# The output stage in two passes over pairs of tiles, with seven block products for each large product

**Trace summary.** How to read it: one execution, slowest core, us unless ns; L and a number is a source line. 1 busy time by engine, 2 the same in 40 slices (tenths; PEclk the granted TensorE clock), 3 DMA queues, 4 the chain that set the end, 5 groups by cost and what they waited for, 6 DMA issues and landing times. The chain is left out here.

```text
span 2567.7 us, 37923 instructions
## 1 busy us (share of the span) xinstructions
PE 2472.8 (96%) x13620; PEld 2158.5 (84%) x13620; DVE 1701.1 (66%) x3215; ACT 1196.3 (47%) x2438; POOL 380.1 (15%) x226
## 2 busy tenths in 40 slices
PE   6999999999999999999999999979999999999997
PEld 4779888888889888899999998867888888888886
DVE  7887788868886888388888886884343434343434
ACT  4343434343434443288888887973232323232322
POOL 0100000000000000000000000132535353535351
PEclk9999999999999999999999998989999999999998
DMA  3655265535653564666665547976444545444440
GB/s 128 210 158 159 101 206 168 160 111 191 183 138 129 188 178 123 200 201 201 209 197 181 171 135 258 323 221 133 120 116 119 116 119 116 118 117 120 115 110 25
DMA packets 352693, 402.52 MB, mean 157 GB/s; under 512 B 83856, under 2 KB 257056, under 8 KB 346784
## 3 DMA queue, kind: packets, MB, share of 16 engines
q1 hardware_dynamic: 348544, 390.34, 51.4%
q0 software_dynamic: 4000, 10.25, 1.2%
HBM read 265.50 MB, written 136.07 MB: 156 GB/s over the span
## 5 line engine op out<-in xcount | busy, mean ns | idle before, releaser
L1655 DVE TENSOR_TENSOR y_lo<-y_raw,y_hi 128x1024 fp32r<-128x1024 f32 x32 | 39.2, 1225 | 390.0 <-ACT y_hi L1152 390.0
L939 POOL DMA_DIRECT2D yb_d<-y_b x32 | 20.4, 637 | 1582.7 <-ACT y_b L1194 1573.5
L1555 DVE CUSTOM_DVE_ANT_0 prob<-psum,bias 128x640 f32<-128x640 f32 (+4 forms) x256 | 199.1, 778 | 74.8 <-issue 74.2
L1123 ACT ACTIVATE prob<-prob,small 128x640 f32<-128x640 f32 (+4 forms) x256 | 203.9, 797 | 62.1 <-DVE small L1555 62.1
L994 ACT ACTIVATE wop_hi<-w_raw 128x512 fp32r<-128x512 f32 x272 | 165.4, 622 | 132.8 <-DVE w_raw L1293 104.4
L1757 PE MATMUL psum<-xs_lo_b,wop_hi 128*128 128x512 f32 x528 | 206.2, 391 | 0.0
L1757 PE MATMUL psum<-wo_hi,y_hi 128*128 128x512 f32 x512 | 203.5, 397 | 2.2 <-DVE wo_lo L1650 1.5
L1571 DVE TENSOR_TENSOR pt_lo<-psum,pt_hi 128x640 fp32r<-128x640 f32 (+4 forms) x256 | 199.2, 778 | 4.1 <-ACT pt_hi L1132 4.1
L1757 PE MATMUL psum<-wo_lo,y_hi 128*128 128x512 f32 x512 | 200.5, 392 | 0.0
L1757 PE MATMUL psum<-wo_hi,y_lo 128*128 128x512 f32 x512 | 200.4, 391 | 0.0
L1757 PE MATMUL psum<-wg_hi,hT_hi 128*128 128x512 f32 x512 | 199.4, 390 | 0.0
(11 more groups left out here) (213 smaller groups left out, 6461.0 us busy)
## 6 DMA issues: line engine op xcount, KB each, us to landing
w_raw<-in_w_blocks SPq DMA_DIRECT2D x152, 256.0 KB, 4.2
qk_d<-stage_out SPq DMA_DIRECT2D x72, 512.0 KB, 4.5
v_d<-stage_out SPq DMA_DIRECT2D x64, 320.0 KB, 2.3
bq_d<-stage_out SPq DMA_DIRECT2D x64, 256.0 KB, 3.9
g_d<-stage_out SPq DMA_DIRECT2D x64, 256.0 KB, 2.3
ya_d<-y_a SPq DMA_DIRECT2D x128, 128.0 KB, 2.5
bq<-bq_d SPq DMA_DIRECT2D x32, 512.0 KB, 5.5
y_two<-ya_d SPq DMA_DIRECT2D x32, 512.0 KB, 4.7
```

What stands on the lines that cost most here:

```text
L939: pool.dma_start(yb_d[pair * P:pair * P + 4 * HEAD, t0:t0 + 4 * CHUNK].rearrange("(h d) t -> d h t", d=HEAD), y_b[y_rows(d), d % 2, :, :]) ...
L1123: act.activation(prob[:, r, NBW - n * P:NBW], prob[:, r, NBW - n * P:NBW], ACT.Exp, bias=a_low(r), scale=-1.0, accum_out=a_sum[:, s, t:t + ...
L1555: dve.tensor_tensor_reduce(out=prob[:, r, NBW - n * P:NBW].rearrange("p (a b) -> p a b", a=2), in0=psum[:, 0:2, 0:n * P // 2], in1=bias[:, ...
L1655: dve.tensor_tensor(y_lo[:, :, :], y_raw[:, s, :, :], y_hi[:, :, :].bitcast(f32), ALU.subtract).then_inc(y_split, 1)
```

**Starting point.**

| what | value |
|---|---|
| time, median of 3 runs | 2572.09 us (2567.99 to 2572.98) |
| span of the profiled execution | 2567.7 us |
| TensorE busy (matmuls) | 2472.8 us, 96% |
| VectorE busy | 1701.1 us, 66% |
| ScalarE busy | 1196.3 us, 47% |
| GpSimd busy | 380.1 us, 15% |
| HBM traffic | 265.50 MB read, 136.07 MB written |

**Reference program.**

```python
# SEQ 4096, D_MODEL 1024, p: 4096 x 256
ya = chunk_relbias_attention(...) * silu(ag)
yb = sliding_window_sink_gqa(...) * silu(bg)
mix = concatenate([ya, yb], -1) @ w_out          # 4096x1024 @ 1024x1024
h = DN_ALPHA * x + mix
h = h + sigmoid(h @ w_ple_gate) * (p @ w_ple_proj)   # 1024x1024, 256x1024
out = layer_norm(h, ln_g, ln_b)
```

**Patch.** The output stage becomes two passes over 16 pairs of tiles (256 rows). The first pass computes `h = alpha x + mix` for a pair and stores it to DRAM (`h_d`); the second loads it, transposes it, multiplies by the gate weights, adds the embedding and normalizes. In each pass the 256x1024 by 1024x1024 product is seven products of a 256-row pair's half blocks (128x512 by 512x512, 12 matmuls of 512 columns each), of which four take sums and differences of blocks on the left, made by VectorE, and four take them on the right, made once by GpSimd during attention A and kept in DRAM (`tw_d`). Partial results are joined in PSUM or by VectorE. The embedding of a pair is four quarter products of six matmuls behind the seventh gate product. The pair's loop is written out instead of a hardware loop.

```diff
+            for w in range(2):                 # gpsimd, once
+                for k in range(4):
+                    ... loads of two row strips
+                    pool.tensor_tensor(t3, b22, b12, ALU.subtract).then_inc(t_mixed, 1)
+                    pool.tensor_tensor(b12, b12, b11, ALU.subtract).then_inc(t_mixed, 1)
+                    pool.tensor_tensor(b22, b22, b12, ALU.subtract).then_inc(t_mixed, 1)
+                    pool.tensor_tensor(b21, b21, b22, ALU.subtract).then_inc(t_mixed, 1)
+                    pool.dma_start(tw_d[w, :, k].rearrange("n p c -> p n c"), tmix[:, 1:5, :])
...
+            def load_two(q):      # 128 x 8 x 256, and load_g, load_r, load_rows of the same size
+                sp.dma_start(two[:, :, :], ya_d[:, :, :, :, columns(q)]...)
+            def store_rows(q):
+                sp.wait_ge(h_part, BLOCKS * (q + 1))
+                sp.dma_start(h_d[q * PT:q * PT + PT, :]..., h[:, h_slot(q), :, :])
...
+            for q in range(PAIRS_C):            # sync, first pass
+                if q > 0:
+                    store_rows(q - 1)
+                if q + 2 < PAIRS_C:
+                    sp.wait_ge(blk_split, BLOCKS * (q + 1))
+                    load_g(q + 2)
+                if q + 3 < PAIRS_C:
+                    sp.wait_ge(y_ready, 2 * (q + 2))
+                    load_yb(q + 3)
+                if q + 2 < PAIRS_C:
+                    if q > 0:
+                        sp.wait_ge(h_stored[h_slot(q - 1)], 16 * h_turn(q - 1))
+                    load_rows(x, q + 2, q + 2)
+                if q + 3 < PAIRS_C:
+                    sp.wait_ge(g_scaled, q + 3)
+                    load_r(q + 3)
+                    sp.wait_ge(y_ready, 2 * (q + 2) + 1)
+                    load_two(q + 3)
...
+                if q == PAIRS_C - 1:
+                    for i in range(BLOCKS):
+                        sp.wait_ge(prodc_done, block_count(q, i))
+                        load_c_block(1, i)
...
+            for q in range(1, PAIRS_C):         # gpsimd, first pass
+                scale_gate(q)                   # g <- g * r, 128 x 2048
+                join(q)                         # two <- two + two, 128 x 1024
+                gate_y(q)                       # g <- g * y, twice 128 x 1024
...
+            def mix_blocks(done, a11, a12, a21, a22):      # vector, 128 x 512 each
+                dve.tensor_tensor(s1, a21, a22, ALU.add).then_inc(mixed_done, 1)
+                dve.tensor_tensor(s2, s1, a11, ALU.subtract).then_inc(mixed_done, 1)
+                dve.tensor_tensor(s3, a11, a21, ALU.subtract).then_inc(mixed_done, 1)
+                dve.tensor_tensor(s4, a12, s2, ALU.subtract).then_inc(mixed_done, 1)
...
-            def product(bank, l_hi, l_lo, r_hi, r_lo, kts, split0=None):
-                for n in range(2):
-                    for k in range(kts):
-                        mm(dst, l_hi[:, k, :], r_hi[:, k, cols], k == 0, False)
-                        mm(dst, l_hi[:, k, :], r_lo[:, k, cols], False, False)
-                        last = mm(dst, l_lo[:, k, :], r_hi[:, k, cols], False, k == kts - 1)
...
+            def c_product(bank, q, i, start):
+                pe.wait_ge(blk_split, block_count(q, i))
+                for k in range(4):
+                    bh, bl, wh, wl = blk_hi[i][:, k, :], blk_lo[i][:, k, :], c_hi[i][:, k, :], c_lo[i][:, k, :]
+                    for n, (b, w) in enumerate(((bh, wh), (bh, wl), (bl, wh))):
+                        last = pe.matmul(psum[:, bank, :], b, w, start=start and k + n == 0, ...)
+                last.then_inc(prodc_done, 1)
...
-            with pe.Fori(0, 5) as it:
-                for i in range(6):
-                    t = 6 * it + i
-                    ple(t, i % 2)
-                    gate(t)
-                    transpose_h(t + 1, (i + 1) % 3)
-                    mix(t + 2)
+            for q in range(PAIRS_C):            # tensor, first pass
+                for i in range(BLOCKS):
+                    if q == 0:
+                        pe.wait_ge(c_split, 2 * (i + 1))
+                    ...
+                    c_product(3 * (q % 2) + BANK[i], q, i, i in (0, 1, 5))
+                    if q == PAIRS_C - 1 and i >= 3:
+                        transpose_block(0, i - 3)
+            for n in range(PAIRS_C):            # second pass
+                for i in range(BLOCKS):
+                    ...
+                    c_product(BANK[i], q, i, i in (0, 1, 5))
+                    if i < 3:
+                        transpose_block(n, i + 4)       # four transposes
+                    elif n + 1 < PAIRS_C:
+                        transpose_block(n + 1, i - 3)
+                for o in range(4):
+                    ple(n, o)                           # six matmuls
```

More of the change, by code:

```diff
@@ new lines, in build @@
+        WSHAPE, BSHAPE = [P, 4, H], [P, 4, P]
+        c_hi05 = sb("c_hi05", [P, 6, 4, H], f32r)
+        sb("gap0", [P, 128])
+        raw3 = under("raw3", WSHAPE)
+        c_lo3 = sb("c_lo3", WSHAPE, f32r)
+        mixed02 = sb("mixed02", [P, 3, 4, P])
+        sb("gap1", [P, 384])
+        c_hi6 = sb("c_hi6", WSHAPE, f32r)
+        blk_hi01, blk_lo01 = (sb(n, [P, 2, 4, P], f32r) for n in ("blk_hi01", "blk_lo01"))
+        sb("gap2", [P, 128])
+        raw4 = under("raw4", WSHAPE)
+        c_lo4 = sb("c_lo4", WSHAPE, f32r)
@@ new lines, in build @@
+        mixed3 = sb("mixed3", BSHAPE)
+        p_raw = under("p_raw", [P, 2, 2, PT])
+        yb_0 = sb("yb_0", [P, 4, PT])
+        sb("gap3", [P, 384])
+        raw5 = under("raw5", WSHAPE)
+        c_lo5 = sb("c_lo5", WSHAPE, f32r)
+        raw6 = under("raw6", WSHAPE)
+        c_lo6 = sb("c_lo6", WSHAPE, f32r)
+        blk_hi26, blk_lo26 = (sb(n, [P, 5, 4, P], f32r) for n in ("blk_hi26", "blk_lo26"))
+        h = sb("h", [P, 3, 2, D_MODEL])
+        gated_sb = under("gated_sb", [P, 2, D_MODEL])
@@ new lines, in build @@
+        g_1 = sb("g_1", [P, KT, PT])
+        p_hi = under("p_hi", [P, 2, PT], f32r)
+        with ExitStack() as over:
+            over.enter_context(nc.sbuf_tensor("p_hi_under", [P, 2, PT], f32r))
+            p_lo = over.enter_context(nc.sbuf_tensor("p_lo", [P, 2, PT], f32r))
+        yb_1 = sb("yb_1", [P, 4, PT])
+        m5 = sb("m5", [P, H])
+        sb("gap4", [P, 256])
+        raw02 = under("raw02", [P, 3, 4, H])
+        c_lo02 = sb("c_lo02", [P, 3, 4, H], f32r)
+        wp_hi = under("wp_hi", [P, 2, D_MODEL], f32r)
@@ new lines, in build @@
+        two = sb("two", [P, KT, PT])
+        lng = under("lng", [P, D_MODEL])
+        with ExitStack() as over:
+            over.enter_context(nc.sbuf_tensor("lng_under", [P, D_MODEL], f32))
+            lnb = over.enter_context(nc.sbuf_tensor("lnb", [P, D_MODEL], f32))
+        g_0 = sb("g_0", [P, KT, PT])
+        wp_raw = under("wp_raw", [P, 2, D_MODEL])
+        wp_lo = under("wp_lo", [P, 2, D_MODEL], f32r)
+        r_c = sb("r_c", [P, KT, PT])
+        stage.close()
+        g_c, yb = (g_0, g_1), (yb_0, yb_1)
@@ new lines, in build @@
+        c_hi = [c_hi05[:, i] for i in range(6)] + [c_hi6[:, :, :]]
+        c_lo = [c_lo02[:, i] for i in range(3)] + [t[:, :, :] for t in (c_lo3, c_lo4, c_lo5, c_lo6)]
+        c_raw = [raw02[:, i] for i in range(3)] + [t[:, :, :] for t in (raw3, raw4, raw5, raw6)]
+        blk_hi = [blk_hi01[:, i] for i in range(2)] + [blk_hi26[:, i] for i in range(5)]
+        blk_lo = [blk_lo01[:, i] for i in range(2)] + [blk_lo26[:, i] for i in range(5)]
+        mixed = [mixed02[:, i] for i in range(3)] + [mixed3[:, :, :]]
@@ new lines, in build @@
+        h_loaded, h_stored = ([sem(f"h_{n}{i}") for i in range(3)] for n in ("loaded", "stored"))
+        mixed_done, blk_hi_done, blk_split = sem("mixed_done"), sem("blk_hi_done"), sem("blk_split")
+        prodc_done, h_part, m5_done = sem("prodc_done"), sem("h_part"), sem("m5_done")
+        hT_done = sem("hT_done")
+        snapc_done, gate_sum, sig_done = sem("snapc_done"), sem("gate_sum"), sem("sig_done")
+        wp_loaded, wp_hi_done, wp_split = sem("wp_loaded"), sem("wp_hi_done"), sem("wp_split")
@@ L779, in store_recip_b, with load_c_block @@
                                  ).then_inc(brecip_stored, 16)
[L781 to L793, removed]
+            def load_c_block(w, i):
+                if i in (0, 3, 5):
+                    r0, c0 = {0: (0, 0), 3: (H, H), 5: (H, 0)}[i]
+                    src = (w_out, w_gate)[w][r0:r0 + H, c0:c0 + H].rearrange("(k p) c -> p k c", p=P)
+                else:
+                    src = tw_d[w, {1: 0, 6: 1, 2: 2, 4: 3}[i]].rearrange("k p c -> p k c")
+                sp.dma_start(c_raw[i], src).then_inc(c_loaded[i], 16)
@@ L809, in _ @@
-            for step in range(B_ALL + B_DRAIN):
+            block_steps = [step for step in range(5 * B_ALL // 8, B_ALL) if step % 4 in (1, 2)][:5]
+            for step in range(B_ALL):
                 group, since = step // GROUP, step % GROUP
@@ L844, in _ @@
+                if step == 3 * GROUP + 10:
```

(339 more changed lines are left out.)

558 lines of the change are left out of this document (247 added, 311 removed).

**Predicted.** The prediction took TensorE to bound the output stage: 2572 us, less about 62 us over 16 pairs, plus 6 us for start, change between passes and tail, gives 2516, taken as 2514 us, range 2499 to 2540.

**Outcome.** New time over old: 1.0472, so slower.

The kernel took 2693.88 us (median of 4, 2691.87 to 2697.26) against 2572.53 us before: ratio 1.0472, 95% interval 1.0457 to 1.0487. The forecast was 2514 us, 2499 to 2540. The profiled execution took 2692.92 us.

A forecast was written before the change was run, and what follows sets the result against it.

The forecast's parts named there:

- Both fit: Output stage: VectorE's 11 of 19.6 us, then 21 of 28 us, and GpSimd's 12 of the first 19.6 fit beside TensorE.
- the term for TensorE: First pass, output stage: TensorE takes some 19.6 us a pair, at 0.227 us a matmul.
- base of 2572: Whole kernel: the 2572 us before the change, from which the forecast took 62 us and to which it added 6.
- The tail: After the last embedding product: two tiles are normalized, not one, about 4 us over the earlier 13 us.
- The way to slower: First pass: transfers at 236 GB/s make a pair 24.5 us instead of 19.6, returning 78 us, 2592 us; chance of slower 0.06.
- the gain of 3.85: Output stage, per pair: 5.45 us from 24 fewer matmuls, less 1.3 us for 12 transposes and 0.3 us for switching.

**Why the prediction was wrong.**

**Main cause.** In the first pass a pair of tiles took 30.0 us where 19.6 were forecast. The load of the scale factors r reads eight rows for 64 partitions at once and moves at 84 GB/s for 12 us; the load of y (`two`), the store of h and the load of the gate g, issued behind it in the same queue, need 13 us more; GpSimd scales g for 4.6 us, and only then is the next r issued. With r read from distinct rows, same bytes and pieces, the kernel took 2608.8 us instead of 2693.9 and its first pass 380 us instead of 477.

**The step that failed.** The prediction took the transfers of the first pass as 17 us a pair and so as hidden behind TensorE's 19.6: it priced 5.8 MB at one rate, 325 GB/s at a share of 0.97. One of the six transfers had a rate of its own, a quarter of that, and it could be read before: the load of 256 KB took 9.8 us to land, at 58 GB/s behind such an issue. The stretch of 20 us from which the rate came carried mostly strips of weights; a load of r was issued in its second half (1730.33 us), and in the last 4 us of the stretch the transfers ran at 135 and 65 GB/s. Even so the queue's own sum is some 25 us (12 + 13); what made it 30 is that scaling is in series with it. With the order alone changed, so that g is issued ahead of r and not behind it, a pair took 25.1 us and the kernel 2636.8 us. With joining and gating alone cut to an eighth, the kernel took 2689.6 us and a pair 29.9 us: that part of GpSimd's work is not in the ring.

**"Both fit" for VectorE and GpSimd.** The prediction added the busy times, 11 and 12 us a pair, for each engine alone, and they did fit. But they are not independent: with the slow read gone, a VectorE operation with both inputs in SBUF took 2.2 to 4.7 us beside a GpSimd operation instead of 0.69. In the change as timed this hardly shows in the steady pairs of the first pass, since VectorE mostly waits then; with the slow read gone a pair took 23.2 us. With GpSimd's work cut to an eighth as well, a pair took 19.0 us and the kernel 2520.7 us. So the term for TensorE was right (19.6 forecast, where 84 matmuls at 0.227 us are 19.1) and the conditions under which it would count were not met.

That 2520.7 is so near to 2514 is in part luck. The first pass took 307 us where 16 x 19.6 = 314 were forecast, the second 30 us too many, and some 29 us of waits and start of the old stage, which the forecast had kept in its base of 2572 us, were nearly gone. Against the kernel before, timed beside it at 2567.4 us, the gain is 47 us and not 58.

**The second pass.** About 28 us a pair forecast, 29.53 measured (embedding products at 2258.32 and 2287.84, and on to 2642.21), some 30 us over the pass with its start. Four transposes and their switching cost 0.44 to 0.63 us against some 0.5 allowed, twelve matmuls 2.72 to 2.79 us, and once a pair TensorE waits 1.17 us, most of the difference. The wait ends just after VectorE has formed the low part of the block before (L1858, done at 2313.45), for which the transposes wait in the program. That low part stands behind four sums, and the first two of them take 2.53 and 2.76 us instead of 0.69 while GpSimd applies the layer norm's weights to the rows before. This is read from the trace alone; no run cut that work of GpSimd. VectorE, GpSimd and TensorE of the kernel after:

```profile
2306.32 2.53 DVE L1819 TENSOR_TENSOR mixed<-h 128x512 f32<-128x512 f32 x1
2308.88 2.76 DVE L1821 TENSOR_TENSOR mixed<-mixed,h 128x512 f32<-128x512 f32 x1
...
2312.77 0.68 DVE L1858 TENSOR_TENSOR blk_lo<-psum,blk_hi 128x512 fp32r<-128x512 f32 x1
...
2305.89 2.42 POOL L1059 TENSOR_TENSOR h<-h,lng 128x1024 f32<-128x1024 f32 x1 [15.88 <-DVE h L1912]
2308.38 2.71 POOL L1061 TENSOR_TENSOR h<-h,lnb 128x1024 f32<-128x1024 f32 x1
...
2313.55 0.63 PE L2265 MATMUL psum<-ident,mixed 128*128 128x128 f32 x4 [1.17 <-issue]
```

**The tail.** Four more microseconds than the 13 of before were forecast; 2691.1 - 2673.4 = 17.7 against 13.3 were measured.

**The way to slower.** It was named as transfers at 236 GB/s, 24.5 us a pair and 2592 us, with a chance of 0.06. Direction and place were right, the mechanism was not: no lower rate held for everything, for with distinct rows and GpSimd's work cut the same bytes ran at 303 GB/s and a pair took 19.0 us. It was one slow load and a chain in series, and so the way was held too unlikely and too cheap: the first pass took 477 us where 314 were forecast, 163 us more.

**The sum in stages.** First pass +163, second pass +30, tail right: 13 us more than the 180 between 2514 and 2694. The forecast's base of 2572 holds 854 - 32 x 25.38 - 13 = some 29 us that 19.6 and 28 us a pair do not have: 10 of them because a tile had taken 25.7 us on average and the 25.38 us is that of one tile, the others mostly at the start of the stage. Against that, 19.6 and 28 us a pair are 0.7 more than the two tiles' 50.8 less the gain of 3.85, 11 us over 16 pairs; and the stage began 4.5 us later (29 - 11 - 4.5 = some 13). Measured against the kernel before, the two passes with their tail took 973 us where the stage had taken 854.

**What to carry to other kernels.**

Price each transfer at its own rate from the trace, by its landing time and the GB/s of the stretch behind its issue, and add what is in series with it: a load that is hidden behind 25 us of TensorE can set the pace when its size doubles and the products get shorter. Where a buffer exists once and its next load waits for its user, draw the ring (load, use, next issue, and what lies before it in the queue) and compare its length with the stage, beside the busy shares. Before counting GpSimd's and VectorE's time as parallel, look whether the VectorE operations beside it have both inputs in SBUF.

**What the runs showed of the hardware.**

A load in which 64 partitions read the same eight rows of 1 KB ran at 84 GB/s and a DMA share of 0.48; with 512 different rows into the same partitions in the same pieces it ran at 205 to 237 GB/s and a share of 1.00 to 1.12, over 4 us of such a load. The distinct rows came from another tensor, with another distance between its rows, so that it is the repetition and not the place of the rows is likely and not shown. Why the load is slower, and why the share stays at half, no run here shows.

A VectorE operation on 512 columns with both inputs in SBUF took 0.69 us without GpSimd and 2.2 to 4.7 us beside it; with one input in PSUM it took 0.67 us beside it as well.

TensorE's granted clock was 0.84 in the first pass (1880 to 2150 us) and 1.00 in the second (2250 to 2600 us). In an idle stretch it fell to 0.50, 1.2 of 2.4 GHz, and stayed there for some microseconds after the matmuls had begun again: 0.50 from 1955 to 1958, 0.57 on average over the 12 us from 1952, with twelve matmuls in 5.01 us. With TensorE busy throughout it was 1.00. The chain of waits through the steady pairs (1775 to 2170 us) has no matmul in it, so the slower clock is a sign of the waiting there and not its cause.
